# The first feed-forward matrix of the second block, by Strassen's scheme on 2 x 2 blocks

**Profile.** The page is one execution under the profiler, slowest core; times in us unless marked ns, Lnnn a source line. Parts: engine busy times, 40 slices in busy tenths (PEclk is TensorE's granted clock), DMA queues, the critical chain, the costliest instruction groups (busy, mean ns, idle before and its releaser), DMA issues.

```text
span 2582.2 us, 29095 instructions
## 1 busy us (share of the span) xinstructions
PE 2431.3 (94%) x9528; PEld 1681.4 (65%) x9528; DVE 1590.8 (62%) x3386; ACT 942.3 (36%) x2311; POOL 634.3 (25%) x653
## 2 busy tenths in 40 slices
PE   8999999987988989999998889899899999999999
PEld 6678655433434556786665556576367888878888
DVE  3864876899877537928777876778657341172000
ACT  2450544445553333523544444432456100162000
POOL 0001333333544400004333334344422000030000
PEclk9999999999999999999999999999999999999999
DMA  8366999999999984559999999999973584424444
GB/s 335 135 231 228 426 422 427 427 416 427 418 427 427 427 356 159 196 217 383 408 427 427 426 427 426 427 426 427 427 287 137 211 307 166 163 98 147 147 158 152
DMA packets 114335, 820.07 MB, mean 318 GB/s; under 512 B 12480, under 2 KB 14576, under 8 KB 15632
## 3 DMA queue, kind: packets, MB, share of 16 engines
q0 software_dynamic: 81584, 593.85, 55.2%
q1 hardware_dynamic: 32608, 224.41, 23.1%
HBM read 817.16 MB, written 1.05 MB: 317 GB/s over the span
## 4 chain that ended last, share of the span: by engine, by line
PE 63%; DMA 17%; DVE 14%; issue 3%; ACT 2%; POOL 0%; ACTq 0%; DVEq 0%; POOLq 0%
PE work L727 46%; DMA arena<-experts,arena 17%; PE acc L727 16%; DVE arena L2181 4%; DVE arena L1893 2%; DVE small L1893 1%; PE work L819 1%; ACT L1562 1%; DVE arena L2078 1%; DVE arena L2088 1%; DVE arena L2082 1%; POOL arena L691 0%; DVE arena L2087 0%; DVE arena L2077 0%; DVE arena L2419 0%
## 5 line engine op out<-in xcount | busy, mean ns | idle before, releaser
L727 PE MATMUL acc<-arena 128*128 128x512 f32 (+1 forms) x1900 | 872.6, 607 | 109.2 <-ACT arena L1572 104.2
L727 PE MATMUL work<-arena,ring 128*128 128x256 f32 (+2 forms) x3460 | 744.0, 376 | 6.1 <-DVE arena L2364 2.0
L691 POOL DMA_INDIRECT arena<-experts,arena x512 | 541.7, 1058 | 831.2 <-PE acc L727 691.9
L727 PEld LDWEIGHTS work<-arena,ring 128*128 128x128 f32 x3460 | 648.2, 190 | 108.6 <-issue 15.7
L727 PEld LDWEIGHTS acc<-arena 128*128 128x128 f32 (+1 forms) x1900 | 354.9, 193 | 528.6 <-issue 351.7
L2181 DVE SCALAR_TENSOR_TENSOR arena<-arena,h 128x1024 f32<-128x1024 f32 x256 | 311.9, 1226 | 167.3 <-DMA arena<-experts,arena 164.5
L2181 DVE SCALAR_TENSOR_TENSOR arena<-arena,acc 128x1024 f32<-128x1024 f32 x256 | 307.7, 1220 | 116.2 <-DMA arena<-experts,arena 112.6
L727 PE MATMUL work<-h,ring 128*128 128x256 f32 x1120 | 257.8, 382 | 4.0 <-DVE h L1893 3.8
L1562 ACT ACTIVATE arena<-arena 128x2 f32<-128x2 f32 x258 | 52.5, 203 | 550.4 <-DVE arena L2181 549.2
L727 PEld LDWEIGHTS work<-h,ring 128*128 128x128 f32 x1120 | 209.3, 190 | 57.9 <-issue 27.6
L727 PE MATMUL work<-lent,ring 128*128 128x256 f32 x992 | 224.2, 379 | 0.0
(11 more groups left out here) (302 smaller groups left out, 2025.1 us busy)
## 6 DMA issues: line engine op xcount, KB each, us to landing
ring<-stream SPq DMA_DIRECT2D x212, 1024.0 KB, 4.9
arena<-stream POOLq DMA_DIRECT2D x36, 1024.0 KB, 5.4
arena<-experts,arena POOLq DMA_INDIRECT x512, 17.1
arena<-na_bias POOLq DMA_DIRECT2D x2, 2048.0 KB, 14.4
small<-stream POOLq DMA_DIRECT2D x4, 1024.0 KB, 14.9
arena<-consts POOLq DMA_DIRECT2D x1, 2304.0 KB, 12.8
lent<-consts POOLq DMA_DIRECT2D x2, 1024.0 KB, 8.2
lent<-stream POOLq DMA_DIRECT2D x2, 1024.0 KB, 8.5
```

Source lines behind the costliest of these rows:

```text
L691: pool.indirect_dma_start(rows[:, m % ROWS, :], None, experts[l], bass.IndirectOffsetOnAxis(ap=expert[:, n:n + 1], axis=0))\
L727: ins = nc.tensor.matmul(o, w, r, start=start, stop=stop, **kw)
```

**Timings so far.**

| what | value |
|---|---|
| median of three runs | 2583.59 us (2582.05 to 2583.99) |
| the profiled execution | 2583.94 us, its span 2582.2 us |
| TensorE matmul busy | 2431.3 us, 94% |
| TensorE weight load busy | 1681.4 us, 65% |
| VectorE busy | 1590.8 us, 62% |
| ScalarE busy | 942.3 us, 36% |
| GpSimd busy | 634.3 us, 25% |
| granted TensorE clock | 0.992 |

**Reference program.**

```python
D_FF = 2816
def swiglu(x, w_in, w_out):              # x (256, 1024), w_in (1024, 5632), w_out (2816, 1024)
    a, g = jnp.split(x @ w_in, 2, axis=-1)
    return (jax.nn.silu(a) * g) @ w_out
```

**Modification.** Two of the 22 hidden tiles stay as they were; the other 20 are made in ten pairs. A pair is a product of 256 tokens x 1024 by 1024 x 512 (256 gate columns, 256 up columns). It is cut into two halves of tokens, two halves of the inner dimension, and gate against up: Strassen's scheme (in Winograd's form) makes the four result blocks from seven block products of 128 x 512 by 512 x 256, four matmuls each, where eight block products would be 32. Now the activations are stationary and the weights move, so a result has tokens on the partitions. VectorE makes four sums of activation halves once in a layer; per pair GpSimd makes two sums of weight blocks (t1, t3) and VectorE two (t2, t4), each 128 x 1024, double-buffered. The partial products pass through two accumulator banks and one of the four banks; ScalarE copies stages of the running chain out, VectorE adds, and four transposes turn the hidden pair back to features on the partitions. GpSimd's loads of modulation pieces are dealt out two per pair, VectorE's dots four per pair.

```diff
-TILES_L2 = (N_FM2 + TM_WIDE) * KD + 4 + 4 + 2 + KD * KD + 2 * KF * KD + KD * KF
+WHOLE = 2
+PAIR_N = 2 * P
+FF_PAIRS = (KF - WHOLE) // 2
+TILES_MIXED2 = (N_FM2 + TM_WIDE) * KD + 4 + 4 + 2 + KD * KD + 2 * WHOLE * KD
+TILES_L2 = -(-TILES_MIXED2 // BT) * BT + 2 * (KF - WHOLE) * KD + KD * KF
+PRODUCTS, COPIES = 6, 5
...
+        half_sums = [raw2, key2.rearrange("p (k t) -> p k t", t=T), sq2[:, 0:2, :], rs2[:, 1:3, :]]
+        half_sums = [h.rearrange("p a b -> p (a b)").rearrange("p (k t) -> p k t", t=P) for h in half_sums]
+        at = rtmp2_at
+        w_sums = [[mix[:, 4 * i:4 * i + 4, :] for i in range(2)]]
+        w_sums += [[arena[:, at + (2 * n + i) * D:at + (2 * n + i + 1) * D].rearrange("p (k n) -> p k n", n=PAIR_N)
+                    for i in range(2)] for n in range(3)]
+        assert at + 6 * D <= prob2_end
...
+            def weight_sums(l, q):
+
+                low, gate_low, up_low = pair_block(l, q, 0)
+                high, gate_high, up_high = pair_block(l, q, 1)
+                if q == 0:
+                    pool.wait_ge(bank_full, ITEMS[f"out2_{l}"][-1] + 1)
+                elif q > 1:
+                    G.need("product", products_of(l, q - 2, PRODUCTS))
+                G.need(f"block_full{low % RING}", 16 * (low // RING + 1))
+                G.step(nc.gpsimd.tensor_tensor(w_sums[0][q % 2], up_low, gate_low, ALU.subtract), "t_pool")
+                G.need(f"block_full{high % RING}", 16 * (high // RING + 1))
+                G.step(nc.gpsimd.tensor_tensor(w_sums[2][q % 2], up_high, up_low, ALU.subtract), "t_pool")
...
+                for q in range(FF_PAIRS):
+                    weight_sums(l, q)
+                    for j in (2 * q, 2 * q + 1):
+                        if l == 0 and j < MOD_PIECES[DEPTH]:
+                            load_mod_piece(pool, DEPTH, j)
...
-                for j in range(2, 2 * KF):
+                for j in range(2, 2 * WHOLE):
                     b = bank(f"ffn{l}", j)
                     group(b[:, 0:T], KD, lambda k: h2[:, k, :], True,
-                          (f"hf2_{l}", 1) if j == 2 else None)
+                          ("hf2", l * KD) if j == 2 else None)
+                align()
+
+                def product(o, left, right, add, inc=None):
+                    for k in range(KD // 2):
+                        mm(o, left[:, k, :], right[:, k, :], not add and k == 0, k == KD // 2 - 1,
+                           inc=(inc or sem("product")) if k == KD // 2 - 1 else None, skip_group_check=True)
+
+                def turn_rows(q):
+                    pe.wait_ge(sem("hid_rows"), pair_count(l, q, 2))
+                    b = bank(f"turned{l}", q)
+                    for i in range(2):
+                        for t in range(TT):
+                            transpose_to(b[:, (i * TT + t) * P:(i * TT + t + 1) * P],
+                                         pair_rows[q % 2][:, 4 + t, i * P:(i + 1) * P], k1("ident"),
+                                         bank_full if i + t == 2 else None)
+
+                for q in range(FF_PAIRS):
+                    low, gate_low, up_low = pair_block(l, q, 0)
+                    high, gate_high, up_high = pair_block(l, q, 1)
+                    assert at[0] == low * BT
+                    t1, t2, t3, t4 = [w[q % 2] for w in w_sums]
+                    s1, s2, s3, s4 = half_sums
+                    chain = acc[:, q % 2 * D:q % 2 * D + T]
+                    other = acc[:, q % 2 * D + 512:q % 2 * D + 512 + T]
+                    pe.wait_ge(block_full[low % RING], 16 * (low // RING + 1))
+                    if q > 1:
+                        pe.wait_ge(sem("product_out"), copies_of(l, q - 2, COPIES))
+                    product(chain, h2[:, 0:4, 0:P], gate_low, False)
+                    pe.wait_ge(block_full[high % RING], 16 * (high // RING + 1))
+                    if q > 1:
+                        pe.wait_ge(sem("pair_sums"), pair_count(l, q - 2, 2))
+                    product(other, h2[:, 4:8, 0:P], gate_high, False)
+                    pe.wait_ge(sem("half_sums"), 4 * (l + 1))
+                    pe.wait_ge(sem("t_dve"), pair_count(l, q, 1))
+                    pe.wait_ge(sem("product_out"), copies_of(l, q, 1))
+                    product(chain, s2, t2, True)
+                    pe.wait_ge(sem("pair_sums"), pair_count(l, q, 1))
+                    product(other, s4, up_high, False)
+                    if q:
+                        turn_rows(q - 1)
+                    pe.wait_ge(sem("t_pool"), pair_count(l, q, 2))
+                    pe.wait_ge(sem("t_dve"), pair_count(l, q, 2))
+                    pe.wait_ge(sem("product_out"), copies_of(l, q, 2))
+                    product(chain, s3, t3, True)
+                    at[0] += 2 * BT
+                    read(2 * BT)
+                    product(bank(f"mixed{l}", q)[:, 0:T], s1, t1, False, bank_full)
+                    pe.wait_ge(sem("product_out"), copies_of(l, q, 4))
+                    product(chain, h2[:, 4:8, P:T], t4, True)
...
+                        elif n == 0 and k < WHOLE:
+                            copied(pe, f"ffn{l}", 2 * k + 1)
                         elif n == 0:
-                            copied(pe, f"ffn{l}", 2 * k + 1)
+                            if k == KF // 2:
+                                turn_rows(FF_PAIRS - 1)
+                            copied(pe, f"turned{l}", (k - WHOLE) // 2)
...
+                def hidden_out(q):
+                    b = A.full(f"turned{l}", q)
+                    A.free(f(flat(hid[:, WHOLE + 2 * q:WHOLE + 2 * q + 2, :]), b[:, :], ACT.Copy), f"turned{l}", q)
+
+                for q in range(FF_PAIRS):
+                    o = pair_rows[q % 2]
+                    chain = acc[:, q % 2 * D:q % 2 * D + T]
+                    A.need("product", products_of(l, q, 1))
+                    A.step(f(o[:, 0, :], chain, ACT.Copy), "product_out")
+                    A.need("product", products_of(l, q, 3))
+                    A.step(f(o[:, 1, :], chain, ACT.Copy), "product_out")
+                    A.need("pair_sums", pair_count(l, q, 1))
+                    A.step(f(o[:, 3, :], o[:, 3, :], ACT.Silu), "product_out")
+                    if q:
+                        hidden_out(q - 1)
+                    A.need("product", products_of(l, q, 5))
+                    A.step(f(o[:, 2, :], chain, ACT.Copy), "product_out")
+                    A.need("product", products_of(l, q, 6))
+                    A.step(f(o[:, 6, :], chain, ACT.Silu), "product_out")
+                hidden_out(FF_PAIRS - 1)
...
+                V.need("hf2", (l + 1) * KD)
+                first, last = [h2[:, 0:4, t * P:(t + 1) * P] for t in range(TT)], [h2[:, 4:8, t * P:(t + 1) * P] for t in range(TT)]
+                s1, s2, s3, s4 = half_sums
+                for o, a, b, op in ((s1, first[1], last[1], ALU.add), (s2, s1, first[0], ALU.subtract),
+                                    (s3, first[0], first[1], ALU.subtract), (s4, last[0], s2, ALU.subtract)):
+                    V.step(v.tensor_tensor(o, a, b, op), "half_sums")
+
+                def weight_sums(q):
+                    high, gate_high, up_high = pair_block(l, q, 1)
+                    t1, t2, _, t4 = [w[q % 2] for w in w_sums]
+                    V.need(f"block_full{high % RING}", 16 * (high // RING + 1))
+                    V.need("t_pool", pair_count(l, q, 1))
+                    V.step(v.tensor_tensor(t2, up_high, t1, ALU.subtract), "t_dve")
+                    V.step(v.tensor_tensor(t4, gate_high, t2, ALU.subtract), "t_dve")
+
+                weight_sums(0)
+                for j in range(1, WHOLE):
                     copied(dve, f"ffn{l}", 2 * j)
                     b = V.full(f"ffn{l}", 2 * j + 1)
                     V.free(v.tensor_tensor(hid[:, j, :], silu_a[:, j % 2, :], b[:, 0:T], ALU.mult),
                            f"ffn{l}", 2 * j + 1)
-                    if j > 1:
+                pieces = mod_pieces(DEPTH) if l == 0 else iter(())
+                for q in range(FF_PAIRS):
+                    o = pair_rows[q % 2]
+                    other = acc[:, q % 2 * D + 512:q % 2 * D + 512 + T]
+                    V.need("product", products_of(l, q, 2))
+                    V.need("product_out", copies_of(l, q, 1))
+                    V.step(v.tensor_tensor(o[:, 3, :], o[:, 0, :], other, ALU.add), "pair_sums")
+                    for _ in range(4):
                         next(pieces, None)
-                        next(pieces, None)
+                    b = V.full(f"mixed{l}", q)[:, 0:T]
+                    V.need("product_out", copies_of(l, q, 2))
+                    V.step(v.tensor_tensor(o[:, 4, :], o[:, 1, :], b, ALU.add))
+                    V.need("product", products_of(l, q, 4))
+                    V.step(v.tensor_tensor(o[:, 4, :], o[:, 4, :], other, ALU.add), "pair_sums")
+                    V.need("product_out", copies_of(l, q, 4))
```

(115 more changed lines are left out.)

2 lines of the change are left out of this document (1 added, 1 removed).

**Forecast.** TensorE was taken to set the pace in both layers' feed-forward: 34.0 us saved less 8.7 us of transposes, net 25.3 us, to 2558.3 us. With about 1 us for gaps it predicted 2559 us, range 2554 to 2571.

**Outcome.** The edit cost 1.4% of the run time.

The kernel became slower: 2619.88 us (median of 4 runs, 2618.13 to 2620.04) against 2582.82 us, ratio 1.0141 with a 95% interval of 1.0129 to 1.0153. The change cost 37 us where a gain of about 24 was forecast.

A forecast was written before the change was run, and what follows sets the result against it.

The forecast's parts named there:

- TensorE's saving: Feed-forward of both layers: twenty pairs save 160 matmul records, 34.0 us, less 8.7 us for 80 transposes, net 25.3 us.
- The durations of the new work: Per pair: VectorE's 1024-wide sums 1.23 us each, additions and multiplications about 0.42, GpSimd's sums an estimated 3.1 each.
- How GpSimd acts on VectorE: Feed-forward: VectorE seems slower next to GpSimd, 0.716 us against 0.42 for 256 elements, which may eat layer 0's reserve.
- a reserve of 2 us in layer 0: Layer 0 pairs: VectorE has about 10 us of work in about 12.4, leaving 2 us or so in reserve.
- layer 1 has plenty: Layer 1 pairs: VectorE, with about 5 us of new work a pair, has plenty of reserve against slowing by GpSimd.
- The price of a pause: TensorE's stream: about 1 us allowed for starts and small gaps; on the slower path, waits of 2 us a pair.
- The forecast's path to the slower side: Layer 0's engines slow each other, and a longer copy-add-turn chain costs TensorE 2 us per pair in both layers: 2598 us; slower 0.05.
- The loads of the dots' weights: Layer 0: four modulation dots a pair at 1.23 to 1.3 us were counted; DMA queues were said to have room.

**Why the prediction was wrong.**

The main cause of the measured outcome: the two weight sums that the change gives GpSimd hold VectorE off, and VectorE's late addition makes TensorE pause in nearly every pair of layer 1 and in every second pair of layer 0. With GpSimd's sums cut to a thirty-second of their width (but for the first two pairs of layer 0) and all else left alone, the kernel took 2562.27 us where the kernel before took 2584.14 in the same session; as made it took 2619.88 against 2582.82.

**TensorE's saving: right.** The forecast took 160 matmul records of 0.213 us away (34.0 us) and added 80 transposes (8.7 us), 25.3 us net. A pair of hidden tiles that nothing holds up fell from 13.81 to 12.52 us, 25.8 us in twenty pairs. Where layer 1 ran without pauses its stage fell from 224.9 us to between 212.1 and 213.9.

**The durations of the new work: right or too high.** The wide sums of VectorE took 1.22 us alone as forecast, those of GpSimd 2.35 us where 3.1 were estimated.

**How GpSimd acts on VectorE: the step that failed.** The forecast saw in the trace that 256-element instructions of VectorE took 0.716 us beside GpSimd and 0.42 otherwise, read that as a slowdown, and set it against a reserve of 2 us in layer 0, while "layer 1 has plenty". The two figures are of different operations, and 0.716 is a mean over both cases. In the kernel before (shortest, median and longest in ns):

```profile
L1893 DVE SCALAR_TENSOR_TENSOR arena<-arena x49: 483/831/839, 1924.8 to 2269.4; 128x256 f32<-128x256 f32 x49
```

Alone this operation takes 0.48 us, in a row beside GpSimd's 0.83. It is a standstill for about as long as the other engine's instruction lasts, not a slowdown by a factor. Before, GpSimd's instructions next to VectorE were 0.78 us long, so the wait was short; the new ones are 2.35 us, and a multiplication of 0.42 us took 2.46. With the same sums made in four instructions each it took 0.70 to 0.81 us on average, and the kernel 2574.47 us. The Trainium skill states this in "SBUF — State Buffer", sections "Who interferes with whom" and "Summary: rules for kernel authors": a VectorE instruction with two SBUF inputs contends with a GpSimd instruction that reads SBUF, and the one that comes second waits until the first has finished. The traces agree for the long sums, with 2.46 us for 0.42, ended 0.28 us after the sum. Beside short ones the wait was less than their whole length: 0.83 us for 0.48 beside instructions of 0.78.

**The reserve was taken over the whole pair and not at its place: the same step.** In layer 1 VectorE is idle for about 6 to 7 us of each pair, yet between the end of the sixth product and the addition behind the second product of the next pair it has three additions, two weight sums and two multiplications, about 4.8 us in 5.2 us; beyond these 0.4 us the addition may be about 1 us late before TensorE notices. Both GpSimd sums fell there and cost 4.1 us, so an estimated 2.7 us were left over; six pairs of layer 1 paused 2.5 to 2.7 us. With the same sums begun only after that addition the kernel took 2578.76 us, 42 us less as measured against the kernel before, with layer 1 at 213.5 us: they then fell into the idle part.

**The price of a pause was left out.** The forecast's path to the slower side had two engines that slow each other in layer 0 and, through a longer chain of copy, addition and turn, 2 us of waiting in each pair of both layers, and priced it at 2598 us, with a chance of 0.05 for slower. The pauses summed to 38.4 us, about the 40 of that path; that the two agree is in part luck, since they fell on some of the pairs with 2.5 to 4.7 us each, and the chain was not their cause. The matmuls after them took another 23.4 us, since the clock fell (eight records 3.46 us for 1.89). That is the difference to 2619.88.

**The loads of the dots' weights: a smaller step missed.** The forecast had no term for VectorE waiting for them. With GpSimd's sums cut short VectorE waited 17.6 us for them in layer 0, mostly without harm: that stage took 221.2 us, 5.8 more than the count of matmuls gives, 4.7 of them in the first two pairs, where GpSimd's sums had their full width. With the sums made in quarters three pairs of layer 0 took 18.8 to 19.4 us for 12.5, each behind a wait of 3.3 to 4.3 us for such weights. What these waits cost by themselves is open; in the kernel as made there is one, of 3.2 us.

**What to carry to other kernels.**

Before work is given to GpSimd beside a busy VectorE, look at what VectorE does at that moment: if it has instructions with both inputs in SBUF on a path that TensorE waits for, each can be late by about the whole length of one GpSimd instruction. Put GpSimd's work where VectorE waits, make it in short instructions, or leave it on VectorE if there is room: these three brought the kernel from 37 us slower to 5.4, 9.7 and 12.9 us faster than before. And count a reserve between the two waits that enclose it, not over the whole pair, and add to each pause in a dense stream of matmuls the slow ones that may follow it.

**What the hardware showed.**

An addition with one of its inputs in PSUM, the banks that TensorE writes, was not held. Timeline of the kernel after, first pair of layer 1:

```profile
2385.62 3.12 POOL L756 TENSOR_TENSOR arena<-ring 128x1024 f32<-128x1024 f32 x1 [4.79 <-DMA ring<-stream]
2386.56 0.42 DVE L2630 TENSOR_TENSOR arena<-arena,work 128x256 f32<-128x256 f32 x1
2387.02 0.42 DVE L2638 TENSOR_TENSOR arena<-arena,acc 128x256 f32<-128x256 f32 x1
```

Both ran in 0.42 us while a GpSimd sum was under way, where an instruction of the same size with both inputs in SBUF took 2.46. The Trainium skill says in "SBUF — State Buffer", section "Who interferes with whom", that a VectorE instruction with at most one SBUF input does not contend, outside its two-port modes; this trace agrees, with these 0.42 us.

In layer 1 of the kernel after, six products came behind a pause of 2.5 to 2.7 us in an otherwise full stream of matmuls. Five of them took 3.26 to 3.58 us, for most of it at the lower of TensorE's two clock levels (at the higher a product takes 1.89 us), and one 1.99 us; the products behind pauses of 0.50 and 0.64 us also took 1.99 us.
